# Nine gate units of a delta-rule stage from fp32 to three fp32r products

## What was changed

Seven gate units ("y", "norm", "k", "ln", "e") stay as they were. The other nine of each layer multiply in fp32r: ScalarE copies the weight slot to a high part, GpSimd subtracts it from the slot for the low part, and the input `hT` is split in the same way once per layer, its low part written over `hT`. Three pairs of buffers hold the split weights.

```diff
+WHOLE = sum(UNITS[s] for s in ("y", "norm", "k", "ln", "e"))
+GATE_S = 2 * KD - WHOLE
...
+        mg, lg = over("mg", [P, KD, N], slab_at, NH * (3 + N) + 4), over("lg", [P, KD, N], where(hT), 0)
+        vpairs = ((where(bpk), 0, where(ckk), 0), (where(cpk), 0, where(bt), 0), (arena_at, 12 * B1, arena_at, 13 * B1))
...
# TensorE
                 def unit(u):
-                    if u < 2 * KD:
+                    if u < WHOLE:
                         project(("in", l, UT + S5_STEPS + u), lambda k: hT[:, k, :], KD)
+                    elif u < 2 * KD:
+                        i, name = u - WHOLE, ("in", l, UT + S5_STEPS + u)
+                        assert stream.pos == unit_at(l, u) and stream.blk == 0
+                        if i == 0:
+                            pe.wait_ge(sem("lg_done"), l + 1)
+                        pe.wait_ge(sem("vlo_done"), GATE_S * l + i + 1)
+                        ps = open_bank(pe, name)
+                        for k in range(KD):
+                            ins = three(ps, vsplit[i % len(vsplit)], k, mg[:, k, :], lg[:, k, :], k == 0, k == KD - 1, k == 0)
+                        close(ins, name)
...
# ScalarE, in unit(l, u), after a gate's sigmoid
+                    if WHOLE <= u < 2 * KD - 3:
+                        gate_high(l, u - WHOLE + 3)
...
# ScalarE, in mixer(l)
-                for step in ("norm", "k", "ln", "e"):
+                for step in ("norm", "k"):
                     fill(step)
+                act.activation(mg[:, :, :], hT[:, :, :], ACT.Copy).then_inc(sem("mg_done"), 1)
+                fill("ln")
+                gate_high(l, 0)
+                gate_high(l, 1)
+                fill("e")
...
                     fill(f"sq{s}")
+                gate_high(l, 2)
                 for step in ("pr2", "turn"):
...
+            def gate_high(l, i):
+
+                n = unit_at(l, WHOLE + i)
+                act.wait_ge(landed[n % RING], 16 * (n // RING + 1))
+                act.activation(vsplit[i % len(vsplit)][0][:, :], ring[:, n % RING, :], ACT.Copy).then_inc(sem("vhi_done"), 1)
...
# GpSimd, in layer(l), ahead of the wait for sp_done
+                filled(pool, ("in", l, UT + S5_STEPS + WHOLE - 1))
+                pool.wait_ge(sem("mg_done"), l + 1)
+                pool.tensor_tensor(lg[:, :, :], hT[:, :, :], mg[:, :, :].bitcast(F32), ALU.subtract).then_inc(sem("lg_done"), 1)
+                for i in range(GATE_S):
+                    pool.wait_ge(sem("vhi_done"), GATE_S * l + i + 1)
+                    hi, lo = vsplit[i % len(vsplit)]
+                    pool.tensor_tensor(lo[:, :], ring[:, unit_at(l, WHOLE + i) % RING, :], hi[:, :].bitcast(F32),
+                                       ALU.subtract).then_inc(sem("vlo_done"), 1)
```

More of the change, by code:

```diff
@@ L205, in trunk_program @@
                   for i, (a, b, c, e) in enumerate(pairs)]
+        mg, lg = over("mg", [P, KD, N], slab_at, NH * (3 + N) + 4), over("lg", [P, KD, N], where(hT), 0)
+        vpairs = ((where(bpk), 0, where(ckk), 0), (where(cpk), 0, where(bt), 0), (arena_at, 12 * B1, arena_at, 13 * B1))
+        vsplit = [(over(f"vhi{i}", [P, SLOT * P], a, b), over(f"vlo{i}", [P, SLOT * P], c, e))
+                  for i, (a, b, c, e) in enumerate(vpairs)]
         hth, htl = over("hth", [P, 3, D], slab_at, 0), over("htl", [P, 3, D], where(bpk), 0)
@@ L349, in trunk_program, with unit_at @@
         Y_AFTER = [7, 11, 15]
+        def unit_at(l, u):
+            at, k = (FFN0_END if l else ADA_S) + UT + S5_STEPS + ADA_S * len(ADA_IN[l]), 0
+            for step, n in UNITS.items():
+                k += n
+                if u < k:
+                    return at + u
+                at += LATE.get(step, 0)
         def out_at(l, i):
@@ L567, in out_product @@
             def out_product(ps, i, b, xh, xl, first, last, begins, frees):
-                hi, lo = gsplit[i % len(gsplit)]
+                return three(ps, gsplit[i % len(gsplit)], b, xh, xl, first, last, begins, frees)
+            def three(ps, pair, b, xh, xl, first, last, begins, frees=0):
+                hi, lo = pair
                 for n, (w, x) in enumerate(((hi, xh), (lo, xh), (hi, xl))):
```

## What the kernel has to compute

```python
proj = h @ p['w_in'][l]
u, qkv, z, a_lg, b_lg, gate_a, gate_b = jnp.split(proj, split_at, axis=-1)
...
o, S = gated_delta_chunked(q, k, v, g, beta, S0.astype(f32))
...
merged = jax.nn.sigmoid(gate_a) * branch_a + jax.nn.sigmoid(gate_b) * branch_b
out = merged @ p['w_out'][l]
```

## Where the time went without the edit

| what | before |
|---|---|
| median of 3 runs | 2025.51 us (2022.48 to 2027.29) |
| profiled execution, its time / its span | 2024.09 us / 2022.3 us |
| busy TensorE / VectorE / ScalarE / GpSimd | 98% / 76% / 54% / 9% |
| chain that ended last, TensorE's share | 88% |
| gate and input products in plain fp32 (`bank<-hT,ring`), share of the chain with the GLU | 15% |

### Profiler output for the unedited kernel

The page is one execution under the profiler, slowest core; times in us unless marked ns, Lnnn a source line. Parts: engine busy times, 40 slices in busy tenths (PEclk is TensorE's granted clock), DMA queues, the critical chain, the costliest instruction groups (busy, mean ns, idle before and its releaser), DMA issues.

```text
span 2022.3 us, 30784 instructions
## 1 busy us (share of the span) xinstructions
PE 1975.8 (98%) x11638; PEld 1663.1 (82%) x11638; DVE 1534.9 (76%) x2213; ACT 1099.3 (54%) x1347; POOL 181.4 (9%) x257
## 2 busy tenths in 40 slices
PE   7999999999999999999999999999999999999996
PEld 3778888999998778889888888888888888888885
DVE  6895327655673976247798998989989898898986
ACT  2214214445432232124587777877778777787773
POOL 3540012000005330031000000000000000000000
PEclk9999999999999999999899999999999999999997
DMA  9585344555552564436399999999999999999992
GB/s 348 194 284 209 118 134 174 198 179 183 172 184 64 188 215 145 147 100 222 123 366 369 345 349 327 362 369 347 348 328 362 372 344 345 327 365 370 345 346 98
DMA packets 143051, 523.93 MB, mean 259 GB/s; under 512 B 16192, under 2 KB 16704, under 8 KB 142272
## 3 DMA queue, kind: packets, MB, share of 16 engines
q1 hardware_dynamic: 140544, 508.82, 69.8%
q10 hardware_dynamic: 1728, 7.90, 1.1%
q0 software_dynamic: 640, 5.35, 0.6%
HBM read 515.57 MB, written 6.43 MB: 258 GB/s over the span
## 4 chain that ended last, share of the span: by engine, by line
PE 88%; DVE 7%; ACT 2%; POOL 2%; issue 1%; DMA 1%; ACTq 0%; DVEq 0%
PE bank L974 28%; PE bank L282 15%; PE bank L999 14%; PE bank L833 12%; PE bank L454 4%; PE bank L571 3%; DVE wlo L2259 2%; PE bank L470 2%; PE bank L921 2%; PE bank L961 1%; ACT whi L1315 1%; PE bank L419 1%; PE bank L792 1%; PE bank L661 1%; DVE yl L2193 1%
## 5 line engine op out<-in xcount | busy, mean ns | idle before, releaser
L2259 DVE TENSOR_TENSOR wlo<-ring,whi 128x1024 fp32r<-128x1024 f32 x756 | 910.5, 1222 | 148.0 <-ACT whi L1315 146.1
L1315 ACT ACTIVATE whi<-ring 128x1024 fp32r<-128x1024 f32 x756 | 799.6, 1060 | 293.2 <-PE bank L974 145.6
L974 PE MATMUL bank<-whi,gh 128*128 128x512 f32 x896 | 285.6, 400 | 1.9 <-ACT gh L1385 0.8
L974 PE MATMUL bank<-whi,gl 128*128 128x512 f32 x896 | 279.9, 393 | 0.0
L974 PE MATMUL bank<-wlo,gh 128*128 128x512 f32 x896 | 279.0, 393 | 0.0
L282 PE MATMUL bank<-hT,ring 128*128 128x264 f32 x1152 | 272.7, 395 | 5.7 <-issue 3.0
L282 PEld LDWEIGHTS bank<-hT,ring 128*128 128x128 f32 x1152 | 220.1, 194 | 50.1 <-issue 11.7
L974 PEld LDWEIGHTS bank<-wlo,gh 128*128 128x128 f32 x896 | 168.2, 188 | 39.0
L974 PEld LDWEIGHTS bank<-whi,gl 128*128 128x128 f32 x896 | 168.1, 188 | 38.2
L974 PEld LDWEIGHTS bank<-whi,gh 128*128 128x128 f32 x896 | 159.5, 188 | 32.0 <-DVE wlo L2259 2.9
L999 PE MATMUL bank<-whi,eh 128*128 128x512 f32 x448 | 142.3, 399 | 0.3
(11 more groups left out here) (404 smaller groups left out, 2715.1 us busy)
## 6 DMA issues: line engine op xcount, KB each, us to landing
ring<-in_w SPq DMA_DIRECT2D x964, 512.0 KB, 5.2
out_gdns<-arena POOLq DMA_DIRECT2D x2, 2048.0 KB, 10.0
arena<-in_gdn ACTq DMA_DIRECT2D x2, 1536.0 KB, 6.9
xT<-in_x ACTq DMA_DIRECT2D x1, 1056.0 KB, 9.0
out_y<-hT SPq DMA_DIRECT2D x4, 264.0 KB, 2.1
arena<-in_gdn ACTq DMA_DIRECT2D x2, 512.0 KB, 4.2
masks<-in_masks ACTq DMA_DIRECT2D x1, 512.0 KB, 11.1
cpk<-in_cpk SPq DMA_DIRECT2D x1, 512.0 KB, 6.1
```

The costliest lines, as they stand in the source:

```text
L974: ins = pe.matmul(o[half], x[:, k, mine], w[part][:, CH * half:CH * half + CH], start=k == 0 and n == 0, stop=k == KD - 1 and n == 2)
L1315: act.activation(whi[:, m % SPL, :], ring[:, r, :], ACT.Copy).then_inc(sem("hi_done"), 1)
L2259: v.tensor_tensor(wlo[:, m % SPL, :], ring[:, (low.base + m) % RING, :], whi[:, m % SPL, :].bitcast(F32), ALU.subtract).then_inc(sem("lo_d ...
```

## Measured

Change in run time: +0.84%.

The changed kernel takes 2042.22 us (median of 4 runs, 2039.16 to 2042.91), the kernel before 2024.68 us in the same comparison. The ratio is 1.0084, interval 1.0068 to 1.0100: slower, by 17.5 us in the medians. The forecast was no change, 2027 us.

The account below looks back on a forecast made before the run. TensorE's own work was taken to bound the delta-rule stage: 11.5 us gained against 2 x (4 + 2.4 + 0.3) = 13.4 us lost, about 2 us slower, giving 2027 us, range 2016 to 2035.

Parts of the forecast that it names:

- The gain: Delta-rule stage of each layer: a gate unit takes 2.92 us instead of 3.56 us, 11.5 us off over two layers.
- The first wait: Delta-rule stage: VectorE's last two SBUF operations held behind one or two GpSimd operations; TensorE stalls about 4 us per layer.
- The second wait: ScalarE's weight copy waits for a late slot, so the copy of y TensorE needs starts about 2.4 us late per layer.
- a wait at the third level: Third level of the delta-rule stage: 0.3 us more lost per layer, counted together with the second wait.
- The prediction's way to a slower time: Delta-rule stage: both VectorE operations wait a whole GpSimd operation each, weights land late; 4 us more per layer, 2035 us.

## Looking back

### Why the prediction was wrong

The prediction said no change, 2027 us, as the sum of 11.5 us gained by the products and 13.4 us lost in two new waits per layer. The kernel became 17.5 us slower. The step that failed is the price of a wait: the sum took each wait as its idle time alone and put the TensorE clock behind it at nothing, which was 9.3 us over both layers; the two waits themselves were also sized too small. Point by point:

**The gain was right.** A gate unit takes 2.92 us as 24 fp32r products and took 3.56 us as 16 plain fp32 records, 0.64 us less, 18 times: 11.5 us.

**The first wait was named rightly and sized too small.** It was to be about 4 us per layer: VectorE's last two operations with both inputs in SBUF, held behind one GpSimd operation (3 us) or two (5 us), the input's low part and the first weights' low part. TensorE stood still for 5.12 us in each layer, because both operations were held, one behind each GpSimd operation (4.64 and 2.71 us instead of 0.69 us each). The input's low part itself took 4.66 us; the prediction had about 5 us, from rows that give 5.6 us, so its length did not make the forecast wait too short. With GpSimd's start moved behind these two operations, and nothing else changed, the kernel took 2025.2 us instead of 2042.2 us.

**The second wait was named rightly and sized too small.** ScalarE's copies of y were to start 2.4 us late, behind a weight copy whose slot lands late. TensorE waited 3.96 us in layer 0 and 3.46 us in layer 1. The load was issued 1.2 us after TensorE had begun the next weights, which the prediction had left out, and it took 4.17 and 3.66 us from issue to landing, where 3.4 us had been taken. With the two weight copies moved behind the copies of y the kernel took 2025.6 us.

**What the sum lacked: the clock behind each wait.** The prediction counted each wait as idle time alone. In the rows, TensorE's granted clock (1.00 is 2.4 GHz, 0.50 is 1.2 GHz) was 1.00 through the delta-rule stage before. After the change it was 0.77 in the 6.9 us behind the first wait and 0.55 in the 6.3 us behind the second, in layer 0, while TensorE was busy without a gap. The 48 records of the first level took 12.45 us instead of 5.62 us to the next unit there: 3.96 us of the difference is waiting, 2.9 us is the clock. For the 128 records of "e" and the squarings it is 5.1 us of waiting and 1.8 us of clock. Over both layers the four blocks lost 27 us: 17.7 us of waiting, 9.3 us of clock. Without the clock the balance would have been 17.7 + 0.7 - 11.5, 7 us slower, and with it 16.2 us, against 17.5 us measured. (The 0.7 us is a wait at the third level, 0.35 us per layer, that the prediction had at 0.3 us.) The prediction's way to a slower time, both VectorE operations held and the weights landing late, is what came about; at 2035 us it too lacked the clock. The Trainium skill, in "TensorE: Matmul & The Clock Gate", section "HAM oscillation — how this bites in real kernels", tells of a kernel that waits for a DMA at each step and so begins each step at the lower clock; the 0.55 behind the second wait, which goes back to a DMA, agrees.

**Outside the two blocks** the profiles, whose spans differ by 18.7 us, show 3.4 us more. In each layer 16 plain fp32 records behind the gates took 5.44 us instead of 3.76 us, at a clock of 0.69 and without a wait right ahead of them. They were back at 3.76 us with the weight copies moved and stayed slow with GpSimd's start moved alone, so they go with the second wait; how is open. The S5 stages ran 2.3 us longer in layer 0 and 3.0 us shorter in layer 1, which nearly cancel.

**The main cause** is thus not the products but where their preparation was put: GpSimd's subtraction over VectorE's last two SBUF operations, and ScalarE's copies of weights that had not landed ahead of copies that TensorE needs. That cost 17.7 us of waiting and 9.3 us of lower clock, against 11.5 us gained. It is shown by putting both elsewhere. With all products and all of the split work kept and only these two moved, the kernel took 2011.4 us: 30.9 us faster than the changed kernel and 13.3 us faster than the one before (ratio 0.9954, interval 0.9933 to 0.9976, so 5 to 14 us), and both blocks ran in their old time at a clock of 1.00.

**That the idle time brings the clock down in these two blocks, and not the fp32r products,** is shown from two sides. The kernel before, with plain fp32 units and three GpSimd subtractions that nobody reads put at the same place, had TensorE wait 3.7 us and then run at 0.76; the kernel with both moves has all of the fp32r products and 1.00 in these blocks. The kernel with the unread subtractions took 2040.4 us, 15.7 us over the kernel before. Its stalls and the slow records behind them explain 11 us of it. In stages that nothing touched, 3.0 us more lie behind the gates and 2.7 us around the S5 stage of layer 1; why is open.

### What to carry to other kernels

- Before giving GpSimd work in a dense stage, list VectorE's operations there with both inputs in SBUF that someone waits for, and start GpSimd behind the last of them; here one semaphore wait was worth 17 us, 13 us of it in the two stages themselves by the profiles.
- An engine that works in order should not take a copy of data that may not have landed ahead of a copy that TensorE waits for: put it behind. Moving two copies was worth 16.7 us.
- Price a new stall of TensorE of some 4 to 5 us as more than its length: here each cost 1.7 to 3.1 us again through the clock behind it.

### What the runs showed of the hardware that was not expected

- VectorE gets its turn between two GpSimd operations that follow each other, but only for one operation: of the two that were held in the changed kernel, each waited behind a GpSimd operation of its own (4.64 us with one of 4.66 us, 2.71 us with the next). With three unread subtractions put there in the kernel before, it was the same (3.69 us with one of 3.70 us, 2.27 us with one of 2.34 us).
- GpSimd pays too: the two subtractions of 1,024 columns next to the held VectorE add took 5.55 us, the same two alone 4.67 us.
- The clock behind a wait of 3.96 us (0.55 in 6.3 us) was lower than behind one of 5.12 us (0.77 in 6.9 us), so the length of a wait by itself did not tell what followed it in these runs. The clock also fell with no wait right ahead: 0.69 over 5.45 us behind the gates of the changed kernel's layer 0, after 12.2 us in which TensorE shows no idle time.
